# Second attention: split value products instead of fp32 ones

## The chip, the cores and the metric

One core of a Trainium2 chip. The time is the device time of one execution, in microseconds (us); the kernel before was timed in three runs. The engines are named as the profile names them: PE is TensorE's matmul side and PEld its weight loads, DVE is VectorE, ACT is ScalarE, POOL is GpSimd, SP is SyncE.

## What is computed

Two transformer blocks follow each other, on 512 tokens of width 1024. The change lies in the attention of the second block: eight heads with a forget gate ("fox") and eight dilated heads, each with 64 values per key.

```python
proj = xn @ w_in                       # queries, keys and values of both kinds
# fox: causal softmax attention; c is the running sum of log f
s = q @ k.T * scale + c[query] - c[key]
p = softmax(where(key <= query, s, NEG_INF))
out = p @ v
# dilated: three (window, dilation) patterns, mixed by their denominators
h = h + concat(fox_out, dil_out) @ w_out
```

The three dilated patterns are computed in one pass: the exponentials are multiplied by how many patterns hold the key (`cnt`), and then normalised.

## The kernel before

All engines walk one list, `STEPS`, built by `build_schedule`; each engine does its own part of every step, in the list's order, and semaphores join them. Attention heads are numbered 0 to 27: 0 to 11 belong to the first block, 12 to 19 are the fox heads and 20 to 27 the dilated ones. Step kinds in the second attention, for head `a`, query block `qb` and key block `kb` (four blocks of 128 each):

- `("S", a, qb)`: PE makes a row block of scores (L1205, mask L1207 or L1209), DVE takes the row maximum (L1822), ACT the exponential (L1344).
- `("W", a, qb)`: DVE normalises the row block: reciprocal (L1832) and scaling (L1833); for dilated heads a product with the counts comes first (L1831).
- `("X", a, kb)`: PE transposes the probabilities of a key block (L1218); ACT copies them from PSUM to `PT` (L1528, `high_probs`), four slots.
- `("L", a, kb)`: nothing on any engine so far.
- `("PV", a, kb)`: PE's value product into bank 6, `ob` (L1234). Its stationary operand holds the 64 values of two neighbouring heads, of which one is used; it is fp32, and an fp32 matmul shows as two instructions.
- `("O", a)`: DVE copies the 64 rows of the head from `ob` to `oT` (L1843).

The loop over the heads interleaves head `a` with the scores of head `a + 1`:

```python
for i in range(TB):
    STEPS.append(("X", a, i))
    if j + 1 < ATT2:
        STEPS.append(("S", a + 1, i))
    STEPS.append(("L", a, i))
    if i:
        if j + 1 < ATT2:
            STEPS.append(("W", a + 1, i - 1))
        STEPS.append(("PV", a, i - 1))
```

After it, for heads 12 to 24, comes one projection of 24 matmuls (L1077, kind `qk2`), queries or keys of a later pair of heads: behind an odd head a query projection, behind an even one a key projection, which the next head's scores need at once. Then follow `("W", a + 1, 3)`, `("PV", a, 3)` and `("O", a)`. ACT copies a projection out in two halves of 64 rows (L1344, 64x512). In each of these heads ACT also makes the high part of the next weights (L1437) right behind its copy of key block 1, and POOL subtracts it to make the low part (L928). After heads 25 to 27 the steps `("split", "o", ...)` make high and low parts of the outputs (L1586, L1767).

Scores and transposed blocks share a ring of five PSUM banks; a bank is free again when ACT has read it. A causal block `kb` needs only columns from `128 * kb` on, so the four transposed blocks, copies and value products have 512, 384, 256 and 128 columns.

Most matmuls of the kernel are split already: an operand is written as a high part of type fp32r and a low part, what is left of it, and products of parts take the place of one of fp32. Values of the second block are made by `values()` (L1099) in banks 3 to 6, in two rounds of four weight chunks, and ACT copies each bank to `VA` or `VB` (L1372).

## Time and profile before

| | us |
|---|---|
| median of three runs | 2494.78 (2489.89 to 2496.72) |
| the profiled execution's own time | 2494.25 |
| its span, first to last instruction | 2492.4 |
| PE busy in the span | 2301.0 (92%) |
| DVE, ACT, POOL busy | 1298.2, 901.7, 1174.4 |
| second attention, first scores to last value product | about 755 to 950 |

Times of rows are counted from the span's start. Busy times of an engine overlap those of the others. The mean granted clock of the span is 0.96 of full speed.

### The profile page before, as it was taken

To read this page: it belongs to the slowest core of one execution; us is meant where nothing else is said; L and a number is where in the kernel's file an instruction comes from. 1 tells how busy PE (TensorE), PEld (TensorE's weight loads), DVE (VectorE), ACT (ScalarE), POOL (GpSimd) and SP (SyncE) were. 2 spreads that over 40 slices of the span, in tenths; PEclk is the share of its full clock that TensorE was granted. 3 is DMA by queue.
4 is the path that set the end of the run, shared out by engine and by line. 5 is a ranking of instruction groups with operands and counts; after the bars stand their busy time and mean duration, and the time that the engine had idled before them with its cause. 6 is when DMAs were issued, how large, how long until landed. Compare 5 with 4: busy or idle time off the path is not lost.

```text
span 2492.4 us, 29797 instructions
## 1 busy us (share of the span) xinstructions
PE 2301.0 (92%) x9712; PEld 1782.5 (72%) x9712; DVE 1298.2 (52%) x2403; ACT 901.7 (36%) x1419; POOL 1174.4 (47%) x817
## 2 busy tenths in 40 slices
PE   7999999999999999984687599999999999999998
PEld 5666566787766767764465488888888788888887
DVE  4355433136424563774364366622222488888887
ACT  3554543336434443322121133322222333333333
POOL 3332121244432223376563658888820366556654
PEclk9999999999999999997797799999999999999999
DMA  6554233325321112211233156666643699999997
GB/s 212 190 192 136 70 89 105 93 89 185 116 76 52 43 43 70 83 60 43 76 110 101 55 149 149 141 146 145 135 109 107 227 335 343 356 348 355 356 357 249
DMA packets 208210, 392.32 MB, mean 157 GB/s; under 512 B 56160, under 2 KB 131936, under 8 KB 207872
## 3 DMA queue, kind: packets, MB, share of 16 engines
q1 hardware_dynamic: 151296, 323.89, 39.7%
q0 software_dynamic: 56832, 67.45, 10.6%
q8 instruction: 38, 0.62, 0.1%
q14 instruction: 44, 0.36, 0.0%
HBM read 330.21 MB, written 61.01 MB: 157 GB/s over the span
## 4 chain that ended last, share of the span: by engine, by line
PE 64%; issue 5%; DVE 2%; another core or an unknown queue 2%; ACT 1%; DMA 1%; POOL 0%; DVEq 0%; SPq 0%; ACTq 0%; POOLq 0%
PE bank L1291 27%; PE bank L1302 20%; PE bank L1077 10%; PE bank L1099 2%; PE bank L1234 1%; PE bank L1205 1%; PE bank L1218 1%; PE bank L1270 1%; DVE low L1750 0%; DVE h_low L1772 0%; ACT u_tiles_split L1609 0%; DMA hidden_of_last_block<-staged 0%; PE bank L1280 0%; ACT staged L1344 0%
## 5 line engine op out<-in xcount | busy, mean ns | idle before, releaser
L1291 PE MATMUL bank<-h_high,u_tiles_split 128*128 128x512 f32 x2048 | 647.5, 396 | 53.6 <-issue 51.0
L928 POOL TENSOR_TENSOR u_split<-blocks,u_split 128x1024 fp32r<-128x1024 f32 (+1 forms) x115 | 282.9, 2460 | 703.7 <-ACT u_split L1437 672.7
L1077 PE MATMUL bank<-h_high,u_split 128*128 128x512 f32 (+1 forms) x1712 | 566.1, 405 | 19.0 <-DVE h_low L1772 17.3
L1302 PE MATMUL bank<-v_split,a_split 128*128 128x512 f32 x2286 | 520.3, 390 | 3.8 <-DVE a_split L2062 3.8
L1302 PEld LDWEIGHTS bank<-v_split,a_split 128*128 128x128 f32 x2286 | 430.2, 188 | 93.8 <-DVE v_split L2059 4.6
L1291 PEld LDWEIGHTS bank<-h_high,u_tiles_split 128*128 128x128 f32 x2048 | 392.1, 191 | 143.0 <-issue 59.3
L1291 PE MATMUL bank<-h_low,u_tiles_split 128*128 128x512 f32 x1024 | 405.2, 396 | 20.8 <-issue 20.6
L1920 DVE TENSOR_TENSOR u_tiles_split<-tail,u_tiles_split 128x1024 fp32r<-128x1024 f32 x128 | 156.7, 1226 | 478.4 <-ACT u_tiles_split L1609 459.5
L1077 PEld LDWEIGHTS bank<-h_high,u_split 128*128 128x128 f32 (+1 forms) x1712 | 324.5, 190 | 107.0 <-issue 20.5
L961 POOL DMA_INDIRECT gates<-low x192 | 316.1, 1646 | 86.2 <-issue 58.2
L1077 PE MATMUL bank<-h_low,u_split 128*128 128x512 f32 (+1 forms) x728 | 288.7, 397 | 0.0
L1005 POOL DMA_INDIRECT low<-in_v,low x128 | 148.7, 1162 | 284.6 <-DVE low L2078 131.8
L958 POOL DMA_INDIRECT gates<-low x192 | 199.3, 1038 | 142.7 <-DVE low L2027 86.0
L1291 PEld LDWEIGHTS bank<-h_low,u_tiles_split 128*128 128x128 f32 x1024 | 195.9, 191 | 67.5 <-issue 27.7
L1643 ACT CAST v_split<-tail 128x1024 fp32r<-128x1024 f32 x128 | 134.9, 1054 | 295.3 <-PE bank L1302 228.9
L1344 ACT ACTIVATE tail<-bank 128x512 f32<-128x512 f32 x96 | 57.4, 598 | 441.0 <-PE bank L1291 209.8
L2059 DVE TENSOR_TENSOR v_split<-tail,v_split 128x1024 fp32r<-128x1024 f32 x128 | 156.9, 1226 | 68.1 <-ACT v_split L1643 61.9
L1013 POOL DMA_INDIRECT tail<-hidden_of_last_block,low x128 | 168.2, 1314 | 44.4 <-issue 38.4
L2078 DVE SCALAR_TENSOR_TENSOR low<-low,tail 128x1024 f32<-128x1024 f32 x128 | 163.6, 1278 | 1.6 <-DMA low<-in_v,low 1.3
L1077 PEld LDWEIGHTS bank<-h_low,u_split 128*128 128x128 f32 (+1 forms) x728 | 138.6, 190 | 33.3 <-issue 6.5
L1609 ACT CAST u_tiles_split<-tail 128x1024 fp32r<-128x1024 f32 x128 | 133.0, 1041 | 13.6 <-DMA tail<-in_uT 13.2
L1822 DVE TENSOR_REDUCE low<-bank 128x1 f32<-128x512 f32 (+3 forms) x112 | 59.8, 536 | 143.8 <-PE bank L1207 69.9
(201 smaller groups left out, 2477.1 us busy)
## 6 DMA issues: line engine op xcount, KB each, us to landing
tail<-in_uT SPq DMA_DIRECT2D x128, 512.0 KB
tail<-in_v SPq DMA_DIRECT2D x128, 512.0 KB
gates<-blocks SPq DMA_DIRECT2D x32, 768.0 KB, 5.8
tail<-gates SPq DMA_DIRECT2D x128, 192.0 KB
kept_hidden<-tail SPq DMA_DIRECT2D x96, 192.0 KB
tail<-kept_hidden SPq DMA_DIRECT2D x96, 192.0 KB
blocks<-in_r SPq DMA_DIRECT2D x24, 512.0 KB, 4.1
blocks<-in_conv SPq DMA_DIRECT2D x16, 512.0 KB, 4.2
```

Of the source, the lines that this page charges most:

```text
L928: nc.gpsimd.tensor_tensor(flat(u, 1)[:, 0:n], ring[:, loads[0] % NW, 0:n], flat(u, 0)[:, 0:n].bitcast(F32), ALU.subtract).then_inc(s_wlo, 1)
L958: nc.gpsimd.indirect_dma_start(gate_elements, where, expert_gate[tb][:, k:k + 1], None)\
L961: nc.gpsimd.indirect_dma_start(gate_elements, where, expert_gate[tb][:, k:k + 1], None, compute_op=ALU.add).then_inc(s_sc[tb], 16)
L1005: nc.gpsimd.indirect_dma_start(rows_in[:, k % 4, :], None, v_rows, bass.IndirectOffsetOnAxis(ap=row_no[:, k:k + 1], axis=0))\
L1013: nc.gpsimd.indirect_dma_start(picked[:, k:k + 1], None, hidden_elements, bass.IndirectOffsetOnAxis(ap=hidden_no[:, k:k + 1], axis=0))\
L1077: last = mm(ps[0:m, :], flat(u, part)[:, k * m:(k + 1) * m], x, start=(k == 0 and j == 0), stop=(k == nk - 1 and j == 2))
L1291: last = mm(bank[slot % 2][:, :], U4[:, slot, w, k, :], x[:, k, :], start=(k == 0 and x is hh and w == 0), stop=(k == KD - 1 and w == 1))
L1302: done = mm(bank[2 + 2 * tb + dh][:, :], A2[:, slot, wa, tb * P:(tb + 1) * P], V2[slot // 2][:, slot % 2, wv, dh * T:(dh + 1) * T], start= ...
L1643: nc.scalar.copy(V2[slot // 2][:, slot % 2, 0], VR[:, slot, :]).then_inc(s_vhi, 1)
L1920: V.tensor_tensor(U4[:, slot, 1].rearrange("p k e -> p (k e)"), UR[:, slot, :], U4[:, slot, 0].rearrange("p k e -> p (k e)").bitcast(F32), ...
L2059: V.tensor_tensor(V2[slot // 2][:, slot % 2, 1], VR[:, slot, :], V2[slot // 2][:, slot % 2, 0].bitcast(F32), ALU.subtract).then_inc(s_vlo, 1)
L2078: V.scalar_tensor_tensor(sparse, rows_in[:, slot, :], rated[:, bass.ds(k, 1)], sparse, ALU.mult, ALU.add).then_inc(s_axpy, 1)
```

## The change

For heads 12 to 27 both operands of the value product are written in a high and a low part. The values of one head are laid side by side, 64 high and 64 low columns, as one stationary operand (`V_SPLIT`); the probabilities are split in two moving operands (`PT2`, three slots in place of four). Two products of fp32r per key block, one with the high and one with the low probabilities, add up in `ob`: its upper 64 rows hold the part of the high values, the lower 64 that of the low values, and the head's output is the sum of the two halves. ACT writes the high parts and copies the low half of `ob` to `dtmp`; DVE makes the low parts of probabilities and values and adds the halves. A bank with transposed probabilities is now free when DVE has read it.

```diff
--- before.py
+++ after.py
@@ -522,9 +522,11 @@
         A2 = place("a_split", TAIL + 16384, [4, 2, TD], F32R)
         rows_in = region(4096, 4 * D, 4)
         VA = region(HH + 4096, TB * T).rearrange("p (t h d) -> p t h d", t=TB, h=HEADS)
-        VB = region(R1, TB * T).rearrange("p (t h d) -> p t h d", t=TB, h=HEADS)
         mv = region(mv_off, MB * T, MB)
         PT = region(PT_off, 4 * T, 4)
+        PT2 = place("probabilities_split", PT_off, [3, 2, T], F32R)
+        V_SPLIT = [place("values_split0", HH + 4096, [TB, HEADS, 2, DH], F32R),
+                   place("values_split1", R1, [TB, HEADS, 2, DH], F32R)]
         hh = place("h_high", HH, [KD, T], F32R)
         hl = place("h_low", 4096, [KD, T], F32R)
 
@@ -1087,10 +1093,7 @@
                         pe.wait_ge(s_O, O_no[HEADS + MEM_HEADS - 1])
                     for tb in range(TB):
                         if i == 4:
-                            if tb < TB - 1:
-                                pe.wait_ge(s_vfree, tb + 1)
-                            else:
-                                pe.wait_ge(s_evac, ev(pi[("v2", 3)]))
+                            pe.wait_ge(s_vfree, tb + 1)
                         for k in range(2):
                             t = 2 * c + k
                             if i < 4:
@@ -1183,6 +1186,8 @@
                     was = tiles[tile_before[step]]
                     if was[0] == "S":
                         pe.wait_ge(s_E, s_no[was[1:]])
+                    elif was[1] >= 12:
+                        pe.wait_ge(s_Pl, x_no[was[1:]] - x_block2)
                     else:
                         pe.wait_ge(s_Ph, x_no[was[1:]])
                 return tile_bank[step]
@@ -1198,6 +1203,7 @@
                         p = (a - 12) // 2
                         pe.wait_ge(s_cast, 4)
                         pe.wait_ge(s_init2, 1)
+                        pe.wait_ge(s_vfree, 2 * TB)
                         pe.wait_ge(s_evac, ev(pi[("qk2", 2 * p + 1)]))
                         pe.wait_ge(s_kb[(a - 12) % 4], 16 * ((a - 12) // 4 + 1))
                 ps = score_bank(("S", a, qb))
@@ -1219,18 +1225,27 @@
                 last.then_inc(s_X, 1)
 
             def PV(a, kb):
-                pe.wait_ge(s_Ph, x_no[(a, kb)])
+                if a >= 12:
+                    pe.wait_ge(s_Pl, x_no[(a, kb)] - x_block2)
+                else:
+                    pe.wait_ge(s_Ph, x_no[(a, kb)])
                 if kb == 0 and a > 0:
                     pe.wait_ge(s_O, O_no[a] - 1)
-                if kb == 0 and a in (0, HEADS, 12, 20):
-                    last_v = {0: ("uv", TB - 1), HEADS: ("mv", MB - 1), 12: ("v2", 3), 20: ("v2", 7)}[a]
+                if a >= 12:
+                    c0, slot = q0(a, kb), (x_no[(a, kb)] - 1 - x_block2) % 3
+                    v = V_SPLIT[(a - 12) // HEADS][:, kb, (a - 12) % HEADS].rearrange("p w d -> p (w d)")
+                    mm(ob[:, c0:T], v, PT2[:, slot, 0, c0:T], start=(kb == 0), stop=False)
+                    mm(ob[:, c0:T], v, PT2[:, slot, 1, c0:T], start=False, stop=(kb == TB - 1)).then_inc(s_PV, 1)
+                    return
+                if kb == 0 and a in (0, HEADS):
+                    last_v = {0: ("uv", TB - 1), HEADS: ("mv", MB - 1)}[a]
                     pe.wait_ge(s_evac, ev(pi[last_v]))
                 c0, nk, slot = q0(a, kb), n_keys(a), (x_no[(a, kb)] - 1) % 4
                 if HEADS <= a < 12:
                     v = mv[:, kb, (a - HEADS) * P:(a - HEADS + 1) * P]
                 else:
-                    pair = (a if a < HEADS else (a - 12) % 8) // 2 * 2
-                    v = (VA if a < 20 else VB)[:, kb, pair:pair + 2, :].rearrange("p h d -> p (h d)")
+                    pair = a // 2 * 2
+                    v = VA[:, kb, pair:pair + 2, :].rearrange("p h d -> p (h d)")
                 mm(ob[:, c0:T], v, PT[:, slot, c0:T], start=(kb == 0), stop=(kb == nk - 1)).then_inc(s_PV, 1)
 
             def counts():
@@ -1363,14 +1378,16 @@
                 kind, i, _ = PROJ[n]
                 if kind == "v2":
                     if i % 4 == 3:
-                        V = (VA, VB)[i // 4]
+                        V = V_SPLIT[i // 4]
                         for tb in range(TB):
                             if tb < TB - 1:
                                 act.wait_ge(s_vb, (TB - 1) * (i // 4) + tb + 1)
                             else:
                                 act.wait_ge(s_proj, n + 1)
-                            nc.scalar.copy(V[:, tb], bank[3 + tb][:, :].rearrange("p (h d) -> p h d", h=HEADS))\
-                                .then_inc(s_vfree if tb < TB - 1 else s_evac, 1)
+                            nc.scalar.copy(V[:, tb, :, 0, :], bank[3 + tb][:, :].rearrange("p (h d) -> p h d", h=HEADS))\
+                                .then_inc(s_vh, 1)
+                        act.wait_ge(s_vh, TB * (i // 4 + 1))
+                        act.sem_inc(s_evac, 1)
                     return
                 act.wait_ge(s_proj, n + 1)
                 ps = pj[n % 2]
@@ -1522,10 +1539,22 @@
 
                 x = x_no[(a, kb)]
                 act.wait_ge(s_X, x)
+                c0 = q0(a, kb)
+                if a >= 12:
+                    act.wait_ge(s_PV, max(x - 3, x_block2))
+                    nc.scalar.copy(PT2[:, (x - 1 - x_block2) % 3, 0, c0:T], tile_bank[("X", a, kb)][:, c0:T])\
+                        .then_inc(s_Ph, 1)
+                    return
                 if x > 4:
                     act.wait_ge(s_PV, x - 4)
-                c0 = q0(a, kb)
                 nc.scalar.copy(PT[:, (x - 1) % 4, c0:T], tile_bank[("X", a, kb)][:, c0:T]).then_inc(s_Ph, 1)
+
+            def low_half(a):
+
+                act.wait_ge(s_PV, pv_no[(a, TB - 1)])
+                act.wait_ge(s_O, O_no[a] - 1)
+                r0 = DH * (a % 2)
+                nc.scalar.copy(dtmp[r0:r0 + DH, :], ob[DH - r0:2 * DH - r0, :]).then_inc(s_half_O, 1)
 
             def forget(n):
                 act.wait_ge(s_fmag, 1)
@@ -1569,6 +1598,8 @@
                             high_weights(waiting.pop(0))
                 elif s[0] == "post" and s[1] == "forget":
                     forget(s[3][0])
+                elif s[0] == "O" and s[1] >= 12:
+                    low_half(s[1])
                 elif s[0] == "split":
                     for k in range(s[2], s[3]):
                         if s[1] == "b":
@@ -1837,10 +1868,28 @@
                     dve.wait_ge(s_PV, pv_no[(a, n_keys(a) - 1)])
                     end(V.tensor_copy(oT[:, a, :], ob[:, :]), s_O, "s_O")
                     return
-                dve.wait_ge(s_PV, pv_no[(a, n_keys(a) - 1)])
                 h = a if a < HEADS else a - 12
                 r0 = DH * (h % 2)
-                end(V.tensor_copy(oT[r0:r0 + DH, h // 2, :], ob[r0:r0 + DH, :]), s_O, "s_O")
+                dst, src = oT[r0:r0 + DH, h // 2, :], ob[r0:r0 + DH, :]
+                if a >= 12:
+                    dve.wait_ge(s_half_O, a - 11)
+                    end(V.tensor_tensor(dst, src, dtmp[r0:r0 + DH, :], ALU.add), s_O, "s_O")
+                else:
+                    dve.wait_ge(s_PV, pv_no[(a, n_keys(a) - 1)])
+                    end(V.tensor_copy(dst, src), s_O, "s_O")
+
+            def low_probs(a, kb):
+                x = x_no[(a, kb)] - x_block2
+                c0 = q0(a, kb)
+                dve.wait_ge(s_Ph, x + x_block2)
+                V.tensor_tensor(PT2[:, (x - 1) % 3, 1, c0:T], tile_bank[("X", a, kb)][:, c0:T],
+                                PT2[:, (x - 1) % 3, 0, c0:T].bitcast(F32), ALU.subtract).then_inc(s_Pl, 1)
+
+            def low_values(i):
+                for tb in range(TB):
+                    dve.wait_ge(s_vh, TB * i + tb + 1)
+                    V.tensor_tensor(V_SPLIT[i][:, tb, :, 1, :], bank[3 + tb][:, :].rearrange("p (h d) -> p h d", h=HEADS),
+                                    V_SPLIT[i][:, tb, :, 0, :].bitcast(F32), ALU.subtract).then_inc(s_vfree, 1)
 
             def post(kind, i, ns):
                 for n in ns:
@@ -1909,6 +1958,10 @@
                     normalise(s[1], s[2])
                 elif s[0] == "O":
                     O(s[1])
+                elif s[0] == "L" and s[1] >= 12:
+                    low_probs(s[1], s[2])
+                elif s[0] == "proj" and PROJ[s[1]][0] == "v2" and PROJ[s[1]][1] % 4 == 3:
+                    low_values(PROJ[s[1]][1] // 4)
                 elif s[0] == "post":
                     post(s[1], s[2], s[3])
                 elif s[0] == "sum" and s[2]:
```

Left out of the diff: the declarations of the four new semaphores, and the line of the number of transposed blocks before head 12 (`x_block2`).

## Rows read from the trace of the kernel before

**Rows 1.** The page, part 1: busy us by engine, share of the span.

```profile
PE 2301.0 (92%) x9712; PEld 1782.5 (72%) x9712; DVE 1298.2 (52%) x2403; ACT 901.7 (36%) x1419; POOL 1174.4 (47%) x817
```

**Rows 2.** Busy us of each engine by stretch, with counts; granted clock, DMA.

```profile
779.30:803.20 23.90, 22.98 (x110) 16.65 (x109) 11.16 (x26) 11.63 (x30) 5.63 (x4) 1.00 0.15 45
...
924.10:934.30 10.20, 6.21 (x31) 3.79 (x28) 7.46 (x22) 6.88 (x14) 2.35 (x1) 1.00 0.17 54
```

**Rows 3.** Chain of waits, heads 15 and 16: start us, us, what.

```profile
803.84 0.79 issue
...
805.97 0.91 PE bank L1234 x2
...
807.81 0.70 PE bank L1234 x2
...
809.53 0.49 PE bank L1234 x2
810.02 5.48 PE bank L1077 x24
...
816.75 0.60 ACT blocks L1528
...
817.39 1.12 PE bank L1234 x2
```

**Rows 4.** Timeline of ACT and DVE, head 16: start us, us, engine, line, work, [idle before].

```profile
815.52 1.20 ACT L1344 ACTIVATE blocks<-bank 64x512 f32<-64x512 f32 x2 [4.25 <-PE bank L1077]
...
815.81 0.69 DVE L1843 COPY blocks<-bank 64x512 f32<-64x512 f32 x1 [3.82 <-PE bank L1234]
```

**Rows 5.** Timeline of DVE, work with one operand in PSUM.

```profile
2483.20 2.47 DVE L2111 TENSOR_TENSOR low<-low,bank 128x512 f32<-128x512 f32 x4
```

**Rows 6.** Timeline of ACT, DVE and POOL, head 23.

```profile
901.62 0.29 DVE L1822 TENSOR_REDUCE low<-bank 128x1 f32<-128x128 f32 x1 [0.99 <-PE bank L1209]
...
901.95 0.37 ACT L1344 ACTIVATE blocks<-bank,low 128x128 f32<-128x128 f32 x1 [0.48 <-DVE low L1822]
...
902.21 0.47 ACT L1528 COPY blocks<-bank 128x384 f32<-128x384 f32 x1
...
902.50 0.42 DVE L1822 TENSOR_REDUCE low<-bank 128x1 f32<-128x256 f32 x1 [0.59 <-PE bank L1209]
902.57 1.06 ACT L1437 CAST u_split<-blocks 128x1024 fp32r<-128x1024 f32 x1
...
902.84 0.28 DVE L1831 SCALAR_TENSOR_TENSOR blocks<-blocks,low 128x128 f32<-128x128 f32 x1
...
903.36 0.29 DVE L1833 TENSOR_SCALAR blocks<-blocks,low 128x128 f32<-128x128 f32 x1
...
903.71 2.35 POOL L928 TENSOR_TENSOR u_split<-blocks,u_split 128x1024 fp32r<-128x1024 f32 x1 [9.53 <-ACT u_split L1437]
...
904.39 0.56 DVE L1822 TENSOR_REDUCE low<-bank 128x1 f32<-128x384 f32 x1 [0.74 <-PE bank L1209]
...
904.87 1.48 DVE L1831 SCALAR_TENSOR_TENSOR low<-low 128x256 f32<-128x256 f32 x1
```

**Rows 7.** Timeline of POOL and DVE in the first block.

```profile
634.66 2.41 POOL L928 TENSOR_TENSOR u_split<-blocks,u_split 128x1024 fp32r<-128x1024 f32 x1 [0.44 <-POOL branch_weights L928]
...
634.69 2.93 DVE L1876 TENSOR_TENSOR blocks<-low,blocks 128x512 f32<-128x512 f32 x1
```

**Rows 8.** Busy us by stretch, ahead of and in head 12 (PEclk: granted clock).

```profile
756.90:763.70 6.80, 6.80 (x15) 4.44 (x15) 4.03 (x9) 1.74 (x6) 1.31 (x1) 0.50 0.00 0
767.10:770.50 3.40, 2.11 (x12) 1.21 (x12) 1.37 (x4) 3.36 (x9) 1.62 (x1) 1.00 0.51 154
```

**Rows 9.** Chain of waits ahead of head 12.

```profile
753.62 1.44 issue
...
758.69 7.95 PE bank L1077 x24
```

**Rows 10.** Timeline of PE, first value product of head 12.

```profile
769.47 1.12 PE L1234 MATMUL bank<-blocks 128*128 128x512 f32 x2 [1.29 <-ACT blocks L1528]
```

More of the change, by code:

```diff
@@ L601, in program @@
         s_Ph = sem("probability_high_parts")
+        s_Pl = sem("probability_low_parts")
+        s_vh = sem("value_high_parts")
+        s_half_O = sem("low_halves_of_heads_copied")
         s_ct = sem("counts_transposed")
@@ L691, in program @@
         tile_before = {s: ring_of(i)[0] for i, s in enumerate(tiles)}
+        x_block2 = sum(1 for s in STEPS if s[0] == "X" and s[1] < 12)
         s_no = {s[1:]: i + 1 for i, s in enumerate(x for x in tiles if x[0] == "S")}
```

## The prediction

> **What bounds the kernel now.** I read the page first: TensorE (PE) is busy 92% of the span, VectorE (DVE) 52%, ScalarE (ACT) 36%, GpSimd (POOL) 47% [rows 1]. The change touches one stage, the second attention, so next came the busy time by stretches. Two heads of the first kind (779.3 to 803.2) last 23.9 us with PE busy 23.0; head 25, which has no projection beside it, takes 10.2 us with PE busy only 6.2 [rows 2]. So up to head 24 PE sets the pace, and from head 25 on it waits. Then the chain of waits shows where PE stops inside a head. An odd head (here 15, from 803.2) has one stop, 0.79 us ahead of the next head's first scores, which need the projection that ACT is still copying. An even head (16, from 815.5) has one just ahead of its first value product, which waits for ACT's copy P0, 816.75 to 817.34 [rows 3]. In both, ACT is late by the projection's two half copies, 1.20 us [rows 4]. I call the value products PV0 to PV3, the copies of transposed probabilities P0 to P3, and the new DVE low parts L0 to L3.
>
> **What PE saves.** From one product to the next instruction the chain has 0.91, 0.70 and 0.49 us for PV0, PV1, PV2; 24 split products of 512 columns take 5.48 us, 0.228 each [rows 3]. Two of those are 0.46 us, and by their columns 0.34 and 0.23 for PV1 and PV2; with the 0.05 us that follows a product now, the savings are 0.40 + 0.31 + 0.21 = 0.92 us a head. PV3 (128 columns) I leave at no change: no row has a split product so narrow. If narrow ones cost what fp32 does, a further 0.4 us a head is lost; I take the columns' share, since the rows have a matmul's cost going with its columns. All 16 heads: -14.7 us if nothing else moved.
>
> **What is put ahead of PV0.** (1) ACT copies the low half of the finished head, 64x512, before it may copy P0: 0.60 us, half of the pair [rows 4]. (2) DVE's head output now waits for that copy; it was done beside ACT's work before (815.81 to 816.50 [rows 4]). It becomes an add of the same size: DVE ends it 0.62 us after ACT's half copy. Queued behind it on DVE are the row maximum of the next head and then L0; ACT's next exponential waits for that maximum. (3) L0 itself: two-operand DVE work on 128x512 with one operand in PSUM steps at 0.61 us [rows 5].
> Walk of an odd head, 15: ACT's two half copies end at 804.43, the low half at 805.03, P0 at 805.64; DVE adds 805.06 to 805.68, takes the maximum (0.21), L0 runs 805.89 to 806.57, PV0 starts at 806.63. Now it starts at about 805.8: its piece of the chain ends at 806.88, and head 16's takes 1.12 from its start to there [rows 3]. So +0.82.
> Even head, 16: the low half ends at 817.34, P0 at 817.95, the add at 817.99, L0 at 818.88, PV0 starts at 818.94 against 817.39 [rows 3]: +1.55.
> After PV0 nothing waits in heads 13 to 18: L1 ends about 0.8 us after PV0 starts, and PE needs it 1.4 us after; L2 ends 2.5 after, PE needs it 2.85 after. So an odd head changes by +0.82 - 0.92 = -0.10, an even one by +1.55 - 0.92 = +0.63. Head 12 waits for P0 today too and gives about -0.2. Heads 12 to 18: -0.2 + 3 x (-0.10) + 3 x 0.63 = +1.4 us.
> Covered by the projection (5.5 us of PE work): L3, the later exponentials and normalisations. The split of the values (8 subtractions on an idle DVE, ACT's 8 copies as before) has 4.1 us of other banks' products before each bank is used again, for about 1.4 us of work: nothing.
>
> **The collision.** From head 19 on DVE normalises heads of the second kind: a product with the counts, accumulator, reciprocal, scaling. In head 23 this is 902.84 to 903.65, and POOL's weight subtraction begins at 903.71, just behind [rows 6]. The change moves both. POOL hangs on ACT: maximum, exponential 0.33 after the maximum starts, P1 0.26 later, cast 0.36, POOL 1.14: 2.09 us after the maximum starts. DVE now has the maximum 0.21 (0.29 less the 0.08 by which its next instruction starts early), L0 0.61, the second maximum 0.34, L1 0.48 (as the third maximum, of 384 columns too), and the counts product 0.52 ahead of the scaling [rows 5, 6]: 2.16 us. POOL comes first by 0.07 us. What that does, another pair shows: POOL began at 634.66, a DVE subtraction of two SBUF operands 0.03 us later, and it took 2.93 us instead of 0.68 [rows 7]. The scaling would end with POOL, 2.35 us after POOL's start [rows 6]; then come the third maximum 0.48 and L2 0.42, so PV2 starts 5.4 us after the first maximum where PE is ready at 3.8 (0.95 to PV0, 2.85 on): a stop of 1.6 us. An odd head then changes by -0.10 + 1.6 = +1.5, an even one by 0.63 + 1.6 = +2.2.
> The Trainium skill, page "SBUF — State Buffer", section "SBUF: two separate sides", says that the port pair which VectorE and GpSimd share is locked whole by whichever starts first, and that of VectorE's work only two-port modes and two SBUF inputs ask for it. The trace agrees: beside POOL's 903.71 to 906.06 the maximum from PSUM kept its 0.56 us, and the product of two SBUF operands after it took 1.48 [rows 6]. By the rule L0 to L3, with one operand in PSUM, would never wait for POOL, and the sum has them so; if they did wait, the collision would only come in heads 12 to 18 too.
> Heads 19 to 24: 3 x 1.5 + 3 x 2.2 = +11.1 us with the collision, 3 x (-0.10) + 3 x 0.63 = +1.6 without.
>
> **The last three heads.** Head 25 is DVE's: low half, L0, L1, L2, L3 before its last scaling, less what DVE stood idle: +1.7 us with the collision, +0.7 without. Head 26: four low parts (1.6 us) go into gaps in which DVE waits for PE's slow scores: 0. Head 27: PV0 comes behind three low parts of the output, then L0, about 1.4 us later, and the faster products give most back: +0.5.
>
> **The clock.** A stop can cost more than itself. At 753.6 PE stood 1.44 us, and from 756.9 the granted clock was 0.50 (1.2 GHz) for 6.8 us; the projection in it took 7.95 us for 24 products against 5.48, 2.47 us more [rows 3, 8, 9]. The 1.29 us stop of head 12 left it at 1.00 [rows 8, 10]. Even heads will stand about 1.85 us before PV0 (817.1 to 818.9), longer than either. No row says how often that tips it; I take half. In heads 14, 16, 18: 3 x 0.5 x 2.5 = +3.7. In 20, 22, 24 a slow PE would mostly fill the collision's stop: 0. Both ends for the range: none, and all six even heads, +15.
>
> **Sum.** 1.4 + 11.1 + 1.7 + 0 + 0.5 + 3.7 = +18.4 us. On the profiled execution's 2494.25 us (its span of 2492.4 and 1.9 around it) that is 2512.7; the median of the three runs shown, 2494.78, stands 0.5 us above it. Behind the stage PE's own work follows at once, so all of it reaches the end.
>
> **Rivals.**
> *No collision* (27%): the scaling gets in ahead of POOL; the 0.07 us on which it hangs is as small as the steps' own error. 1.4 + 1.6 + 0.7 + 0.5 = +4.2, with none to six falls of the clock +4 to +19, middle +11.7: 2506.
> *The waits don't show* (8%), the case of the other side: P0 is reached before the low half copy matters, so PV0 moves by under 0.9 us in both kinds of heads; from that point PE's saving decides. At full cover -14.7: 2480. Against it: ACT's order is written out, and the low half stands ahead of P0 in every head.
> *They cancel* (7%): PV0's delay of 0.82 to 1.55 is mis-sized by a third, no collision, clock steady: 2494 to 2500.
> *The clock falls in most heads* (8%): each of 13 heads loses 2.5 us, +32 over the 14.7 of the rest: 2541. For it: the stops of an odd head, 0.79 and 0.8 us, lie close together.
> *Forecast* (50%): collision, a few falls, 2508 to 2520.
>
> **Chances.** A measurement of this kernel tells about 0.3% (7.5 us) from no change. Faster: 8%. Within: the cancelling 7% and the lower part of the second case, 12%, together 19%. Slower: 73%. The range, 2498 to 2528, runs from the no-collision sum without a fall to the forecast with every even head's fall; it leaves out the 8% at each end and a few more.
>
> **What would show it.** In the trace after: two value products of 0.23 us each for 512 columns; PV0 stopped behind DVE's subtraction in every head; P0 0.6 us later after ACT's half copies; in heads 19 to 25 a scaling of 128 columns that takes over 2 us beside POOL, and a stop ahead of PV2; a pair of heads 0.5 us longer than now in the first half of the stage and 3.7 us in the second; granted clock under 1.00 somewhere between 780 and 925. The forecast is wrong if the scaling keeps 0.29 us, if narrow split products cost more than their columns (then it is slower still), or if the clock answers the even heads' stops each time.

## The result

| us | before | after |
|---|---|---|
| median | 2491.94 (10 runs, 2489.75 to 2500.21) | 2529.49 (9 runs, 2518.25 to 2538.38 without one disturbed run of 2733.36) |
| profiled execution, its span | 2494.25, 2492.4 | 2527.33, 2525.5 |

The ratio is 1.0138, 95% interval 1.0118 to 1.0159: 29 to 40 us slower. The sign, the stage and just over half of the size (+18.4 us) were forecast. The time lies 1.5 us above the end of the range and 17 above the forecast.

The first part of the page after, busy time, against [rows 1]: PE's sum is 0.6 us lower and DVE's 30.5 higher, and neither tells where 33 us of span went.

```profile
PE 2300.4 (91%) x9712; PEld 1783.8 (71%) x9712; DVE 1328.7 (53%) x2475; ACT 911.3 (36%) x1435; POOL 1167.9 (46%) x817
```

So take the stage head by head. A head's length is here the time from its first transpose to the next head's, read from the timeline of PE. The columns behind the two profiles of after are kernels of the experiments below: 2 (spares), 9 (swap, spares), 6 (one fp32 product), 3 (no low half), 10 (no low parts) and 11 (all three, fewer spares). In us (bold: the mean granted clock of that head was under 0.9 of full speed):

| head | before | after | after, 2nd profile | spares | swap, spares | one fp32 product | no low half | no low parts | all three, fewer spares |
|---|---|---|---|---|---|---|---|---|---|
| 12 | 12.81 | 12.58 | **14.18** | 12.59 | 12.80 | 13.53 | **17.40** | 11.21 | 12.86 |
| 13 | 12.31 | **15.45** | **17.07** | 12.19 | 12.20 | 13.08 | 11.94 | 11.14 | 12.17 |
| 14 | 11.65 | 12.58 | **17.29** | 12.57 | 12.57 | 13.49 | 11.46 | 11.40 | 11.40 |
| 15 | 12.31 | 12.18 | 12.19 | 12.19 | 12.19 | 13.08 | 11.98 | 11.13 | 12.20 |
| 16 | 11.65 | **15.83** | **15.87** | 12.57 | 12.57 | 13.49 | 11.50 | 11.40 | 11.38 |
| 17 | 12.31 | 12.19 | 12.19 | 12.19 | 12.20 | 13.08 | 11.95 | 11.20 | 12.22 |
| 18 | 11.65 | **14.21** | **14.18** | 12.57 | 12.58 | 13.49 | 11.50 | 11.42 | 11.41 |
| 19 | 12.49 | **13.97** | 13.73 | 13.75 | 12.35 | 14.11 | 13.50 | 11.22 | 12.44 |
| 20 | 11.77 | 13.99 | 14.00 | 13.99 | 12.75 | 14.47 | 12.75 | 11.23 | 11.66 |
| 21 to 24 | 48.5 | 55.6 | 55.5 | 55.5 | 50.2 | 57.2 | 52.5 | 44.9 | 48.2 |
| 25 | 10.36 | **11.94** | **11.95** | 11.95 | 11.02 | 10.96 | 11.70 | 10.89 | 10.95 |
| 26 | **10.43** | **13.24** | **11.98** | **12.89** | **12.45** | **12.38** | **13.24** | **12.02** | **11.96** |
| 12 to 26 | 178.3 | 203.7 | 210.2 | 195.0 | 185.9 | 202.3 | 191.5 | 169.2 | 178.9 |

Heads 12 to 26 account for +25.5 of the 33.1 us by which the spans differ. The rest is +0.4 ahead of them, +1.4 in head 27, -0.9 from there to the phase of the expert tiles, +7.5 in that phase, which the change doesn't touch, and -0.8 behind it. The last is taken up with the eighth experiment.

**The collision came where it was put.** Timeline of DVE, POOL and PE, head 23 of after, to stand beside [rows 6]:

```profile
921.66 0.27 DVE L1862 SCALAR_TENSOR_TENSOR blocks<-blocks,low 128x128 f32<-128x128 f32 x1
...
922.14 2.36 POOL L934 TENSOR_TENSOR u_split<-blocks,u_split 128x1024 fp32r<-128x1024 f32 x1 [10.93 <-ACT u_split L1454]
922.17 2.41 DVE L1864 TENSOR_SCALAR blocks<-blocks,low 128x128 f32<-128x128 f32 x1
...
924.51 0.55 DVE L1853 TENSOR_REDUCE low<-bank 128x1 f32<-128x384 f32 x1
924.98 0.41 DVE L1885 TENSOR_TENSOR probabilities_split<-bank,probabilities_split 128x256 fp32r<-128x256 f32 x1
...
925.44 0.38 PE L1237 MATMUL bank<-probabilities_split,values_split 128*128 128x256 f32 x1 [1.14 <-DVE probabilities_split L1885]
```

The scaling begins 0.03 us after POOL and takes 2.41 us; in the heads 19 to 25 it takes 2.27 to 2.41. The maximum, L2 and PV2 (L1237, 256 columns) come behind it in a row, and PE stands 1.14 us.

**PV0 of an even head.** Timeline of ACT, DVE and PE at the start of head 18 of after, to stand beside [rows 3, 4]:

```profile
847.73 1.20 ACT L1359 ACTIVATE blocks<-bank 64x512 f32<-64x512 f32 x2 [3.71 <-PE bank L1083]
...
848.96 0.58 ACT L1557 COPY blocks<-bank 64x512 f32<-64x512 f32 x1
...
849.56 0.59 ACT L1545 CAST probabilities_split<-bank 128x512 fp32r<-128x512 f32 x1
849.64 0.69 DVE L1876 TENSOR_TENSOR blocks<-bank,blocks 64x512 f32<-64x512 f32 x1 [4.89 <-ACT blocks L1557]
850.36 0.29 DVE L1853 TENSOR_REDUCE low<-bank 128x1 f32<-128x128 f32 x1
850.68 0.69 DVE L1885 TENSOR_TENSOR probabilities_split<-bank,probabilities_split 128x512 fp32r<-128x512 f32 x1
...
851.43 0.55 PE L1237 MATMUL bank<-probabilities_split,values_split 128*128 128x512 f32 x1 [1.99 <-DVE probabilities_split L1885]
```

Half copies, low half, addition, maximum, L0, PV0: the forecast's chain. It lasts 3.70 us from the first half copy to PV0, where the walk of head 16 had 3.42 (815.52 to 818.94). The missing 0.28 us are on DVE. Its instructions follow one another by 0.72, 0.32 and 0.75 us here; the walk let them overlap more. PE stands 1.99 us. In an odd head, 15, it stands 0.41 us ahead of PV0 at 810.85.

**The clock.** A fall is a time in which the granted clock is 0.50 of full speed. Busy us of PE by stretch in after: heads 13 and 15, then head 16 in four pieces. A row has the stretch and its length, PE's busy us with the number of instructions, the mean granted clock, and the DMA engines' busy share with the GB/s that they moved.

```profile
779.50:794.90 15.40, 14.04 (x56) 0.78 0.12 36
...
807.50:819.70 12.20, 10.84 (x58) 1.00 0.14 43
```

```profile
819.70:823.00 3.30, 1.72 (x15) 1.00 0.51 159
823.00:827.00 4.00, 3.58 (x11) 0.68 0.01 4
827.00:831.00 4.00, 4.00 (x11) 0.50 0.01 1
831.00:835.50 4.50, 4.50 (x22) 0.97 0.00 0
```

In head 16 the granted clock is 1.00 (2.4 GHz) while PE stands, and falls to 0.50 (1.2 GHz) behind the stop, through the projection, as before head 12 in [rows 8]. That makes 15.83 us where head 14, with a stop as long, takes 12.58. And it isn't only even heads: 13 fell too, to 0.78. Its two stops, ahead of the next head's first scores and ahead of PV0, are those of head 15, which kept 1.00. Timeline of PE, heads 13 and 15 of after:

```profile
781.07 0.46 PE L1211 MATMUL bank<-blocks 65*128 65x128 f32 x2 [0.96 <-ACT blocks L1359]
...
782.82 0.50 PE L1237 MATMUL bank<-probabilities_split,values_split 128*128 128x512 f32 x1 [0.41 <-DVE probabilities_split L1885]
...
809.10 0.46 PE L1211 MATMUL bank<-blocks 65*128 65x128 f32 x2 [0.96 <-ACT blocks L1359]
...
810.85 0.50 PE L1237 MATMUL bank<-probabilities_split,values_split 128*128 128x512 f32 x1 [0.41 <-DVE probabilities_split L1885]
```

### The profile page after: what moved, and what is told of

Same layout as the page of the kernel before. It is cut to its first block, busy times and chain, and to the rows that moved or that the text cites. A ratio compares the mean times of both kernels' runs of the same rounds, so it can differ in the third digit from the quotient of the medians.

```text
span 2525.5 us, 29919 instructions
## 1 busy us (share of the span) xinstructions
PE 2300.4 (91%) x9712; PEld 1783.8 (71%) x9712; DVE 1328.7 (53%) x2475; ACT 911.3 (36%) x1435; POOL 1167.9 (46%) x817
## 4 chain that ended last, share of the span: by engine, by line
PE 61%; another core or an unknown queue 6%; DVE 4%; issue 2%; ACT 1%; POOL 0%; DMA 0%; DVEq 0%; ACTq 0%; POOLq 0%
PE bank L1306 26%; PE bank L1317 20%; PE bank L1083 10%; PE bank L1102 2%; PE bank L1211 1%; DVE probabilities_split L1885 1%; DVE blocks L1864 1%; PE bank L1237 1%; PE bank L1285 0%; DVE low L1781 0%; DVE blocks L1876 0%; PE bank L1224 0%; DVE low L1853 0%; PE bank L1238 0%
## 5 line engine op out<-in xcount | busy, mean ns | idle before, releaser
L1011 POOL DMA_INDIRECT low<-in_v,low x128 | 142.2, 1111 | 289.4 <-DVE low L2131 139.5
L1454 ACT CAST u_split<-blocks 128x1024 fp32r<-128x1024 f32 (+1 forms) x115 | 119.6, 1040 | 23.9 <-PE bank L1102 23.5
```

The lines of the kernel that those rows point to most:

```text
L1011: nc.gpsimd.indirect_dma_start(rows_in[:, k % 4, :], None, v_rows, bass.IndirectOffsetOnAxis(ap=row_no[:, k:k + 1], axis=0))\
```

## The experiments

Each is a variant of the kernel after. Ratios are to the kernel before on the same chip. Medians of before were 2493.1 us for the first four, 2502.7 for the next four and 2499.3 for the last.

**1. The scaling ahead of the low part.**

```diff
+            if i == 1 and j + 1 < ATT2:
+                STEPS.append(("W", a + 1, 0))
             STEPS.append(("L", a, i))
             if i:
-                if j + 1 < ATT2:
+                if i > 1 and j + 1 < ATT2:
                     STEPS.append(("W", a + 1, i - 1))
```

> One swap in VectorE's queue: the first scaling of the next head (128 columns) is issued ahead of the low part of the second probability block, not behind it. Nothing is left out. Theory (the collision): in heads 19 to 25 the 128-column scaling then starts some 0.4 us before GpSimd's low_weights, takes about 0.2 us in place of 2.3 to 2.4, and the stop of TensorE ahead of the third value product (1.1 to 1.2 us) goes; these heads come out 1.0 to 1.6 us shorter each, the kernel 7 to 11 us faster than the changed one, some 24 us over the kernel before (ratio 1.010). Rival (the volume of low parts on VectorE sets the pace, not their order): the scaling is short again, the second value product waits instead, and the heads keep their length (ratio 1.014).

Ratio 1.0128 (1.0097 to 1.0159): no gain that can be told. Not for the rival's reason, though. Stretches of PE, heads 20 and 21:

```profile
886.40:899.20 12.80, 10.87 (x57) 1.00 0.13 42
899.20:914.80 15.60, 14.29 (x57) 0.78 0.11 34
```

Heads 20, 23 and 24 ran at full clock and took 12.78, 12.37 and 12.77 us, 1.2 to 1.4 less than after. Heads 21 and 22, which had kept 1.00 with the collision in them, fell to 0.78 and 0.88 without it; head 19 had 0.88 in both. And heads 12 to 18 fell as often as in the second profile of after. In this profile the swap's gain went into the clock.

**2. Spare products in the stops.**

```diff
+            def spare(count):
+                n = max(i for i, p in enumerate(PROJ) if p[0] == "qk2" and i in issued)
+                pe.wait_ge(s_evac, ev(n - 1))
+                for _ in range(count):
+                    mm(pj[(n + 1) % 2][:, :], idb, msd, start=True, stop=True)
...
+                    if 12 <= s[1] < 27 and s[2] == 0:
+                        spare(8 if s[1] % 2 == 0 else 2)
+                    if 19 <= s[1] < 26 and s[2] == 2:
+                        spare(4)
                     PV(s[1], s[2])
```

> TensorE gets spare bf16 products of 128x512 into the idle projection bank where it would stand: 8 ahead of the first value product of even heads, 2 in odd ones, 4 ahead of the third value product in heads 19 to 25. Nothing is left out and nobody waits for them. Theory (stops of 2 us and more in a head take TensorE to the lower clock): the granted clock stays at 1.00 through heads 12 to 27, heads 13, 16, 18 and 26 lose the 2.5 to 4 us by which they grew and the others keep their length to within 0.3 us: 10 to 13 us faster than the changed kernel (ratio 1.009). Rival (the long heads are long for a wait, and the lower clock only stands beside it): the clock is up and the lengths stay (ratio 1.014), or the spare products push the value products back (over 1.014).

Ratio 1.0084 (1.0066 to 1.0101). Stretches of heads 13, 16 and 19:

```profile
782.70:794.90 12.20, 11.24 (x59) 1.00 0.14 45
819.70:832.30 12.60, 12.34 (x65) 1.00 0.13 42
857.00:870.80 13.80, 12.57 (x64) 1.00 0.12 40
```

Heads 13, 16 and 18 lost 3.26, 3.26 and 1.64 us, and no other head up to 25 moved by over 0.25. So 8.2 us of the first profile of after are the clock's and nothing else's. Up to head 25 the theory stands; head 26, which it named too, kept a clock of 0.76 and lost only 0.35. With the clock held the stage can also be read: odd heads 12.19, even ones 12.57, to 0.02 us each time.

**3. No low half.** Copy and addition are left out; DVE copies 64 rows of `ob` as before the change. In even heads these are the upper rows, of the high values. In odd heads they are rows 64 to 127, which now hold the low values' part, so that the high values' part is what these heads leave out, other than the expectation says. The instructions and their sizes are those of a copy either way.

```diff
-                elif s[0] == "O" and s[1] >= 12:
-                    low_half(s[1])
...
-                    dve.wait_ge(s_half_O, a - 11)
-                    end(V.tensor_tensor(dst, src, dtmp[r0:r0 + DH, :], ALU.add), s_O, "s_O")
+                dve.wait_ge(s_PV, pv_no[(a, n_keys(a) - 1)])
+                end(V.tensor_copy(dst, src), s_O, "s_O")
```

> The low half of the output rows is neither copied by ScalarE nor added by VectorE: the upper rows are copied out as before the change, so the part of the low values is left out of every head's result. Theory (copy and addition stand ahead of the first value product): the stop of 2.0 us ahead of it in even heads falls to 0.8 to 1.4, that of 0.4 us in odd heads stays or goes to 0; 0.1 to 0.4 us less in odd and 0.6 to 1.2 in even heads, and the long stops that the lower clock followed are gone too: 8 to 18 us faster than the changed kernel (ratio 1.007 to 1.011). Rival (the pace is set by the transposed copies and their low parts alone): under 3 us faster.

Ratio 1.0054 (1.0035 to 1.0072), some 21 us less than after, more than the 8 to 18 expected. Heads 13 to 18 kept 1.00, where the two profiles of after hold 8.2 and 14.5 us of falls; head 12 fell to 0.71. At full clock an odd head gives 0.21 to 0.25 us and an even one 1.07 to 1.11 against the kernel with spares. Even heads come out at 11.46 to 11.50, under the 11.65 of before: without the low half the new products and low parts alone would have been a gain in the first half of the stage.

**4. The low half beside the projection.** The last value product moves into the middle of the projection, so that its low half can be copied and added while PE works on the rest.

```diff
+        if j + 1 < ATT2:
+            STEPS.append(("W", a + 1, TB - 1))
+        STEPS.append(("PV", a, TB - 1))
+        STEPS.append(("O", a))
         if j % 2 == 0 and j // 2 + 1 < 8:
             qk2(j // 2 + 1, 1)
         elif j % 2 == 1 and j // 2 + 2 < 8:
             qk2(j // 2 + 2, 0)
-        if j + 1 < ATT2:
-            STEPS.append(("W", a + 1, TB - 1))
-        STEPS.append(("PV", a, TB - 1))
-        STEPS.append(("O", a))
...
+                        if k == 3 and late:
+                            PV(*late.pop())
...
-                    PV(s[1], s[2])
+                    if 12 <= s[1] < 25 and s[2] == TB - 1:
+                        late.append((s[1], s[2]))
+                    else:
+                        PV(s[1], s[2])
```

> In heads 12 to 24 the last value product is issued in the middle of the next query or key projection (after 12 of its 24 products) and the last scaling goes ahead of the addition, so that the low half is copied and added while the projection runs; nothing is left out. Theory (copy and addition cost what they cost because they come between the projection and the first value product): as much gained as by leaving them out, the stop ahead of the first value product falls from 2.0 us to 0.8 to 1.4 in even heads: 8 to 18 us faster than the changed kernel (ratio 1.007 to 1.011). Rival (ScalarE's queue, which evacuates the projection ahead of the first copy, sets that stop): under 3 us faster.

Ratio 1.0056 (1.0036 to 1.0076), as good as leaving it out. Stretches of heads 15 and 16:

```profile
806.70:818.90 12.20, 10.89 (x56) 1.00 0.15 44
818.90:830.50 11.60, 10.52 (x55) 1.00 0.14 45
```

Even heads take 11.7 us, 0.85 less than in the kernel with spares; odd ones stay at 12.2, since their stop only moves (1.15 us ahead of scores which need the projection that ACT is copying). Without copy and addition even heads took 11.5, so some 0.2 us of the 1.1 remain. The rest of the copy's price is one of place.

**5. Swap and spares together.**

> The swap of VectorE's queue and the spare products of TensorE together, on the changed kernel; nothing is left out. Theory (collision and clock add, and the swap alone was hidden by more falls of the clock): against the kernel with the spare products alone heads 19 to 25 come out 1.0 to 1.4 us shorter, 7 to 9 us in all, so a ratio of 1.0045 to 1.0055 to the kernel before. Rival (the order costs elsewhere what it gives at the collision): heads 19 to 25 keep their 13.75 to 14.0 us and the ratio stays at 1.008.

Ratio 1.0059 (1.0037 to 1.0082). Heads 19 to 24 took 13.2 us (odd) and 13.6 (even), only 0.4 to 0.5 less than with spares alone. Neither theory nor rival. What tells it is experiment 1, where the same swap gave 1.2 to 1.4: the four spares ahead of PV2 may have had no stop left to fill. Experiment 9 tests that.

**6. One fp32 product in place of the pair**, in the kernel of experiment 5; the low parts of the probabilities are made but not multiplied.

```diff
-                    mm(ob[:, c0:T], v, PT2[:, slot, 0, c0:T], start=(kb == 0), stop=False)
-                    mm(ob[:, c0:T], v, PT2[:, slot, 1, c0:T], start=False, stop=(kb == TB - 1)).then_inc(s_PV, 1)
+                    mm(ob[:, c0:T], v.bitcast(F32), PT2[:, slot, 0, c0:T].bitcast(F32), start=(kb == 0),
+                       stop=(kb == TB - 1)).then_inc(s_PV, 1)
```

> As the kernel with both the swap and the spare products, but each pair of split value products is one fp32 product again, of the high parts of the probabilities with the split values; all waits, copies and low parts stay, and the products of the low parts of the probabilities are left out of the result. Theory (a split pair saves TensorE 0.40, 0.31, 0.21 and 0 us in the four key blocks): heads 12 to 27 come out 0.9 us longer each, 14 to 15 us in all (ratio 1.010 to 1.011). Rival (the value products lie in the shadow of the waits for copies and low parts, so what they save isn't gained): under 5 us longer.

Ratio 1.0110 (1.0077 to 1.0143). Stretches of heads 15 and 16:

```profile
806.80:819.90 13.10, 12.11 (x57) 1.00 0.14 41
819.90:833.40 13.50, 13.21 (x63) 1.00 0.13 39
```

Heads 13 to 24 are 0.84 to 0.92 us longer than with the pair: the 0.92 of the forecast is really gained in these heads, whatever else happens around it. Head 12 gives 0.76. Head 25, where PE waits anyway, gives nothing (10.96 against 11.02).

**7. All three moves**: swap, last value product in the middle of the projection, and ACT's P0 of even heads ahead of the half copies of the projection; spares in the stops that are left. Only the third move is shown, the others are those of experiments 1 and 4.

```diff
+            steps = list(STEPS)
+            for a in range(14, 26, 2):
+                n = pi[("qk2", a - 12 + 2)]
+                steps.remove(("proj", n))
+                steps.insert(steps.index(("X", a, 0)) + 1, ("proj", n))
-            for s in STEPS:
+            for s in steps:
                 if s[0] == "proj":
                     evac(s[1])
```

> Swap, last value product in the middle of the projection, ScalarE's first copy of even heads ahead of the evacuation of the projection, and spare products in the stops that are left; nothing is left out. Theory (each part pays where it was seen): heads 12 to 18 take 11.7 and 11.6 to 12.2 us, heads 19 to 25 11.8 and 12.3, no fall of the clock up to head 25: level with the kernel before, 2485 to 2497 us (ratio 0.997 to 1.002). Rival (the low parts on VectorE and the copies set a pace of their own in dilated heads, once the collision is gone): 12.5 us and over in these, ratio 1.003 to 1.006.

Ratio 0.9993 (0.9970 to 1.0015), the loss is undone. Heads 13 to 18 take 12.2 and 11.4 us, heads 19 to 24 12.45 and 11.67 against 12.49 and 11.77 before; the clock is 1.00 in all 15 heads.

**8. The kernel after once more.**

> The changed kernel itself once more, for the spread between executions. Theory (the 7 us that the hidden phase took longer in its profile are scatter between executions, as the phase took 794 to 807 us in six profiles, and are no effect of the change): the phase takes 799 to 803 us this time, or the median comes out below 2529. Rival (they belong to this kernel, whose phase starts later against the stream of indirect stores): 806 us and over again. In both, the heads after which the clock fell (13, 16, 18) may be others.

Ratio 1.0146 (1.0118 to 1.0174), median 2537.95. Now five heads fell instead of three, 12, 13, 14, 16 and 18; stretches of heads 13 and 14:

```profile
778.60:795.70 17.10, 15.74 (x57) 0.70 0.10 31
795.70:813.00 17.30, 15.31 (x57) 0.70 0.10 31
```

Heads 12 to 18 hold 16.1 us more than with the clock held, against 8.2 in the first profile. The scatter theory of the expert tiles' phase missed its number: the phase took 812.5 us, on the rival's side. Stretches of that phase, busy us of PE, PEld, DVE, ACT and POOL, in before, after, the kernel with all three moves, and the one with swap and spares:

```profile
1159.10:1958.40 799.30, 723.64 (x3072) 587.24 (x3073) 340.38 (x816) 217.43 (x280) 468.31 (x337) 0.94 0.48 119
```

```profile
1185.50:1992.30 806.80, 722.03 (x3072) 584.77 (x3073) 339.80 (x815) 217.13 (x280) 468.77 (x337) 0.93 0.48 118
```

```profile
1161.80:1978.40 816.60, 717.38 (x3073) 584.15 (x3073) 339.90 (x815) 217.10 (x280) 465.39 (x337) 0.93 0.48 117
```

```profile
1172.10:1965.30 793.20, 714.16 (x3072) 582.48 (x3072) 340.19 (x816) 217.79 (x280) 471.42 (x338) 0.94 0.49 120
```

Over fourteen profiles the same work took 793 to 817 us. Its start doesn't order them: 816.6 from 1161.8, close to where it starts before the change, and 793.2 from 1172.1. By PE's timeline the scatter lies in the first 1000 of the phase's 3072 products, which took 320.7 to 344.3 us; from there to the last product it was 469.8 us in every profile. So a single profile's 7.5 us here is no evidence of the change. What makes the first part longer or shorter wasn't followed. Whether the phase is longer on average after it, by a few us, no run here settles.

**9. Swap without the four spares.** The two lines with `spare(4)` go.

> As the kernel with swap and spare products, less the 4 spare products ahead of the third value product in heads 19 to 25; nothing is left out. Theory (with the collision gone these four had no stop to fill and lay on the path, 0.85 us in each of the seven heads): heads 19 to 25 take 12.4 us (odd) and 12.8 us (even) at a granted clock of 1.00, so the collision was worth 1.2 to 1.4 us a head, 9 us in all; 6 us faster than with the four (ratio 1.003 to 1.004). Rival (the swap gives only the 0.4 to 0.5 us that were seen): 13.2 and 13.6 us again, ratio 1.006.

Ratio 1.0031 (1.0009 to 1.0052). Stretches of heads 19 and 20, and DVE and POOL in head 20:

```profile
851.40:863.80 12.40, 11.39 (x59) 1.00 0.13 43
863.80:876.50 12.70, 12.44 (x63) 1.00 0.15 43
```

```profile
868.24 0.28 DVE L1877 TENSOR_SCALAR blocks<-blocks,low 128x128 f32<-128x128 f32 x1
868.44 0.55 DVE L1898 TENSOR_TENSOR probabilities_split<-bank,probabilities_split 128x384 fp32r<-128x384 f32 x1
868.55 2.36 POOL L936 TENSOR_TENSOR u_split<-blocks,u_split 128x1024 fp32r<-128x1024 f32 x1 [9.80 <-ACT u_split L1467]
```

12.35 and 12.75 us, the theory's numbers. The scaling keeps its 0.28 us, 0.31 ahead of POOL. L1, with one operand in PSUM, runs into POOL's stretch and keeps its 0.55 us, as the Trainium skill's page "SBUF — State Buffer", section "SBUF: two separate sides", has it: such work doesn't ask for the shared ports. The collision is worth 1.40 us in an odd head, 1.24 in an even one and 0.93 in head 25: 8.9 us in all.

**10. No low parts of the probabilities**, in the kernel of experiment 9; they are neither made nor multiplied. The spares ahead of PV0 are 5 and 0 in place of 8 and 2, for the stops are shorter.

> As the kernel with the swap and spare products ahead of the first value product (5 in even heads, none in odd), with the low parts of the probabilities neither made by VectorE nor multiplied, so that their part is left out of the result; split values and the adding of halves stay. Theory (the low part stands between the copy and the value product): the first value product comes 0.6 us earlier in even heads and 0.4 in odd ones and 0.5 us of products go, 0.9 to 1.2 us a head and 14 to 19 us in all against the kernel with the swap and no low part left out (ratio 0.995 to 0.999). Rival (ScalarE's queue, not VectorE's, sets when the value products start): under 0.6 us a head, under 9 us.

Ratio 0.9963 (0.9941 to 0.9984); heads 12 to 26 take 169.2 us against 185.9, 16.7 less. Odd heads from 13 on give 1.0 to 1.1 us, even ones 1.2 to 1.5: the theory. Head 25, which gives 0.13, is the exception. The 16.7 us hold the low parts' second products on PE as well as their making on DVE, and are the largest item that an experiment took out, ahead of the collision's 8.9.

**11 and 12. All three moves with fewer and with no spares.**

> The kernel with all three moves, with fewer spare products from head 14 on: 1 ahead of the first value product in even heads and none in odd ones, the 4 ahead of the first scores of an even head stay; nothing is left out. Theory (in that kernel TensorE stood nowhere in heads 14 to 24, so that spares lay on the path): even heads 0.3 to 0.6 us shorter, odd ones 0.2, the clock still at 1.00, 3 to 5 us faster (ratio 0.997 to 0.998). Rival (the clock falls again in two or three heads): ratio 1.000 to 1.003.

Ratio 0.9992 (0.9973 to 1.0011). Up to head 25 every head is within 0.06 us of experiment 7: the gain of 3 to 5 us wasn't there, since the spares taken out had lain in stops, and the clock held without them.

> The kernel with all three moves and no spare product at all; nothing is left out. Theory (stops of 2 us and more, or several of 1 us in a head, are followed by the lower clock): falls stay out of most heads from 14 on, since their longest stop is 0.5 to 1.1 us, but come in two or three of heads 12, 13, 25 and 26: ratio 0.998 to 1.002. Rival (without spares the clock falls in the middle heads too): ratio 1.004 and over.

Ratio 1.0041 (1.0016 to 1.0065), at the rival's number. In the profile heads 12, 25 and 26 fell, as the theory had it, and head 15, which it hadn't. Head 15 fell behind stops of 1.16 and 0.20 us, head 13 kept 1.00 behind 1.19 and 0.20. No version that computes all of it was measurably faster than before.

## Why the prediction was right, and where it fell short

| term | forecast, us | measured, at full clock where not said |
|---|---|---|
| PE saves, a head | 0.92 | 0.84 to 0.92 (exp. 6) |
| odd head, first half | -0.10 | -0.12 |
| even head, first half | +0.63 | +0.92 |
| head 12 | -0.2 | -0.2 |
| odd, even head, second half | +1.5, +2.2 | +1.26, +2.22 |
| head 25 | +1.7 | +1.6 |
| head 26 | 0 | +2.8 at clock 0.50; +1.6 at 0.64 in the second profile |
| head 27 | +0.5 | +1.4 at 0.50 |
| falls of the clock, heads 12 to 18 | +3.7 | +8.2 and +16.1 |

- **What PE saves** held, and the open question of narrow products with it: PV3's pair takes 0.17 us to the next instruction, where the fp32 product took 0.21 (0.22 in experiment 6).
- **What is put ahead of PV0** held in its chain. The even head was 0.3 us short, because addition, maximum and L0 follow one another on DVE more slowly (0.72, 0.32 and 0.75 us) than the walk had them.
- **The collision** held, place and size: forecast at 1.6 us a head, measured at 1.2 to 1.4. It rested on a lead of POOL of 0.07 us, which is 0.03 in head 23 and 0.15 in head 22, and could have gone the other way. The swap is the rival without it: with the clock held up to head 24 its ratio was 1.0031, +8 us, where that rival's terms without a fall made +4.2; the rest are the even heads' 0.3 us each, head 26 (+2.0 for 0) and head 27 (+1.4 for +0.5), both with a fall.
- **The clock** is the term that was furthest out. It was mis-sized, at +3.7 us for half of three even heads, against 8.2 and 16.1. In the profiles three and then five of heads 12 to 18 fell, odd ones too, and heads 25 and 26 besides. The forecast took even heads alone as candidates, since only their stop was longer than those of before; but head 13 fell behind stops of 0.96 and 0.41 us in its own start. Head 26 is the same error in part, as its zero left the clock out: with all three moves it took 10.49 us at 1.00 (experiment 7) and 11.96 at 0.86 (experiment 11). But before took 10.43 at 0.83, so the mean clock alone doesn't order these, and no run separates fall and waits there. Head 27's +1.4 has a fall in it too: with all three moves and 1.00 it took 5.5 us, as before (5.5), and 6.9 in after.
- **The sum.** Forecast for heads 12 to 27: +18.4. Measured: +27 in the first profile, and +32 for heads 12 to 26 in the second; the ratio says +29 to +40. In the first profile 7.5 us more lie in a phase that the change doesn't touch and that scatters by more than that; whether a few of them are the change's own stays open. The forecast's range was also closed wrongly: its upper end of 2528 was to be every even head's fall, but added these 15 us to a sum that already held 3.7 of them. By its own terms the end was 2494.25 + 14.7 + 15 = 2524, which the measured time passes by 5.5 us.
- **The rivals.** "The clock falls in most heads" (2541, 8%) was nearer than the forecast: the measured 2529.5 is 11.5 us from it and 17 from 2512.7, and that gap is where the range ended too soon.

## What to carry to other kernels

A work item ahead of the first product behind a projection cost 1.1 us a head here where that product was the only stop (even heads), 0.2 in odd heads, and 0.2 once it ran beside the projection; look for its place before judging its price. A stop of PE is priced twice, once as a wait and once by what the granted clock does behind it, and a change that removes a wait can be eaten by the second. Fill the stops with spare products in an experiment: here the clock held through the filled heads, and the waits could be read to hundredths of a microsecond.

## What had not been expected of the hardware

- Falls of the granted clock aren't ordered by the longest stop. In after, heads 14 and 16 both stood 2 us ahead of PV0 and only 16 fell. Heads 19 to 24, which stood ahead of PV2 as well, kept 1.00 in five of six cases in the first profile and in all six in the second; with that stop taken out three of the six fell (experiment 1). What decides it, no run here shows.
- A spare product costs nothing in a stop and 0.22 us outside it: four of them made 0.88 us (13.23 against 12.35 in head 19, experiments 5 and 9).
- The 800 us phase of expert tiles scatters by 23 us between profiles, all of it in the first 1000 of its 3072 products.
